# Three-block model on one core: half of a convolution on GpSimd, a bias flipped on TensorE, and swapped operands in a small MLP

## The chip, the cores and the metric

The kernel runs on one NeuronCore of a Trainium2 chip. Its five engines are TensorE (PE; its weight loads are shown as PEld), VectorE (DVE), ScalarE (ACT), GpSimd (POOL) and SyncE (SP). The metric is the device time of one execution in microseconds (us), here the median of three.

## What is computed

The reference is a transformer-like model on 256 tokens of width 1024, in float32: a first block (ffn, mixer, cross attention, ffn) and two more (ffn, pool, cross, ffn; ffn, nsa, cross, ffn) with RMS norms. Three pieces matter here:

```python
# mixer: causal depthwise convolution of width 4 over 2048 channels, then SiLU
y = lax.conv_general_dilated(u, w[:, None, :], window_strides=(1,), padding=[(CONV_WIDTH - 1, 0)],
                             dimension_numbers=('NWC', 'WIO', 'NWC'), feature_group_count=u.shape[-1])
xbc = jax.nn.silu(y + b)
...
# mixer: differential attention, 8 heads, a learned bias by relative position
rel = k_pos[None, :] - q_pos[:, None]
bias = jnp.transpose(rel_bias[rel_bucket(rel)], (2, 0, 1))
logits = logits + bias[None, :, None]
...
# nsa: 60 blocks (4 heads x 15) of 32 tokens x 64, through a small MLP, for keys and for values
blk = (a[:, :, cmp_idx] + pos).reshape(B, G, n_cmp, NSA_CMP_BLOCK * dh)
return jax.nn.gelu(blk @ w1) @ w2
```

## The kernel before

The activations lie transposed in SBUF, features on partitions, 256 tokens along the free dimension. All weights stream from HBM as 299 tiles of 128x2048. SyncE loads tile after tile into three `raw` buffers. ACT copies each into `w_hi` in a rounded format (L1066), DVE forms `w_lo` = raw - w_hi (L1513); this pair is called the split of a tile, and there are three buffers of it as well. PE forms every product as three matmuls, hi x hi, hi x lo, lo x hi (`mm3`, L505 to L507). A projection (`proj`) takes one tile, 48 matmuls of 256 columns, into one of four PSUM banks (4 to 7); DVE or ACT evacuates the bank and releases it through `bank_free`. Every engine runs a program written out by hand in order, and semaphores tie them together. `evacuate` ends with `next_split`, so the split of the tile three further on stands right behind each evacuation in the queues of DVE and ACT. `chain` on an engine makes the next instruction wait for the one before.

*Convolution (mixer).* Eight projections, j = 0 to 7, give 2 x 128 channels each. For each DVE evacuates into `xp[:, j % 2]` (L1616), splits a tile (L1513), and does four taps for both channel halves c into `cv[:, j % 2]` (L1761, L1763). ACT applies SiLU (L1314) and raises `xbc_ready`; PE transposes four of the results (L795). Behind the last one ACT loads a table and forms decays, DVE forms products (L1775, L1779), and only then PE goes on with the recurrence (L807, L819 to L839). GpSimd has in this stage only the sums of the norm, two DMAs for the bias table, and small powers. The bias of the attention is a table of 8x384 written to HBM and read back by a DMA that shifts each partition by one element (`toep`, L483). As it lands, its rows stand in reversed order of the token.

*Attention (mixer).* To fit that order DVE writes q reversed in each half of 128 tokens (`evacuate_reversed`, L1603), and the transposed outputs are read reversed when they go back (`turn` with base = 4, L1144 and L1639). The order of PE is: four projections for q, `turn`, four for k, four for v, then `logits(0)`, which waits for the last evacuation of v by ACT. The attention runs over 16 units (head, half) through PE (L861), DVE (L1848, L1850), ACT (L1358), DVE (L1860), and PE (L877, L887).

*Compression (nsa).* `blk_parts(i)` holds the 60 blocks as columns, for keys (i = 0) and values (i = 1), in 16 steps of 128 rows. PE multiplies them with two tiles of w1 each: the blocks are the stationary operand (60 columns) and w1 the moving one (256 columns), so the hidden layer comes out as 60x256. ACT copies it to SBUF (L1405), PE transposes it in two pieces (L932), and ACT applies GELU (L1418).

Of the kernel before, what the change touches and what calls it, by code (L numbers as in the profile page):

```python
# [24 lines left out]
ALU = mybir.AluOpType  # L25
# [3 lines left out]
P = 128  # L29
# [94 lines left out]
def program(nc, weights, cols, consts, rows, dtw, w2c, relb, onehot, x_in, mems, out, toep):  # L124
# [3 lines left out]
    with ctx:  # L128
# [141 lines left out]
        up_scaled = sem("up_scaled")  # L270
        group_scaled = sem("group_scaled")
# [27 lines left out]
        hid_copied = sem("hid_copied")  # L299
        hid_turned = sem("hid_turned")  # L300
# [27 lines left out]
        bias_landed = sem("bias_landed")  # L328
        lam_ready = sem("lam_ready")
# [63 lines left out]
        def _(pool):  # L393
# [70 lines left out]
            for i, stage in enumerate(STAGES):  # L464
# [10 lines left out]
                if stage == "mixer":  # L475
# [4 lines left out]
                    pool.dma_start(toep, tab[0:DA_HEADS, 1, :]).then_inc(tab_stored, 16)  # L480
                    pool.wait_ge(tab_stored, 16)
# [18 lines left out]
        def _(pe):  # L500
# [263 lines left out]
            def mixer():  # L764
# [89 lines left out]
                pe.wait_ge(tlo_ready, KC * at.turn)  # L854

# [44 lines left out]
            def nsa():  # L900
# [11 lines left out]
                for i in range(2):  # L912
# [5 lines left out]
                    for half in range(2):  # L918
                        slot = at.tile % SPL
                        pe.wait_ge(lo_ready, at.tile + 1)  # L920
                        for t in range(8):
                            w, b = t * 256, (8 * half + t) * 60
                            last = mm3(PS[0:60, bank, 0:256], bh[:, b:b + 60], bl[:, b:b + 60],
                                       w_hi[:, slot, w:w + 256], w_lo[:, slot, w:w + 256],
                                       half == 0 and t == 0, half == 1 and t == 7)
                        last.then_inc(tile_used, 1)
                        at.tile += 1

                def turn_hidden(i):
                    pe.wait_ge(hid_copied, i + 1)  # L930
                    for c in range(2):
                        last = pe.transpose(PS[:, 1 + i, c * 64:c * 64 + 60],  # L932
                                            area(A_BLK, 2, 256)[0:60, i, c * P:(c + 1) * P], ident[0:60, 0:60])
                    last.then_inc(hid_turned, 1)

                turn_hidden(0)
# [4 lines left out]
                for j, rows_out in enumerate((False, True, False, True)):  # L941
                    next_proj("x", rows_out)
                    if j == 0:
                        turn_hidden(1)
# [115 lines left out]
        def _(act):  # L1060
# [71 lines left out]
            def turn(name, hi, base=0):  # L1132
                if at.tile:
                    act.wait_ge(tile_used, at.tile)
                for c in range(KC):
# [4 lines left out]
                    o, src = hi[:, c, :], PS[:, base + c // 2, (c % 2) * 256:(c % 2 + 1) * 256]  # L1140
                    if base:
                        o, src = (v.rearrange("p (m i) -> p m i", m=TT) for v in (o, src))
                        src = src[:, :, ::-1]
                    act.activation(o, src, ACT.Copy, scale=w).then_inc(thi_ready, 1)  # L1144
# [138 lines left out]
            def mixer():  # L1283
# [18 lines left out]
                for j in range(9):  # L1302
                    if j < 8:
                        evacuated()
                    if j >= 1:
                        i = j - 1
                        act.wait_ge(conv_done, i + 1)
                        if i < 4:
# [38 lines left out]
                for j in range(4):  # L1347
                    evacuate(v[:, :, j * 256:(j + 1) * 256])
                s, wT = area(A_S, 2, 2, S), area(A_WT, 2, 256)
# [35 lines left out]
            def nsa():  # L1385
# [16 lines left out]
                for i in range(2):  # L1402
                    next_split()
                    act.wait_ge(tile_used, at.tile + 1)
                    act.activation(area(A_BLK, 2, 256)[0:60, i, :], PS[0:60, 3 - 3 * i, 0:256], ACT.Copy  # L1405
                                   ).then_inc(hid_copied, 1)
                    next_split()

                def gelu(i):
                    act.wait_ge(hid_turned, i + 1)  # L1410
                    for c in range(2):
                        v = PS[:, 1 + i, c * 64:c * 64 + 60].rearrange("p (g n) -> p g n", g=NSA_KV)
# [7 lines left out]

                gelu(0)
                evacuated()
                gelu(1)
# [77 lines left out]
        def _(dve):  # L1501
# [94 lines left out]
            def evacuate_reversed(out, row):  # L1596

                dve.wait_ge(tile_used, at.tile + 1)
                b = at.proj % 4
                src = PS[:, 4 + b, :].rearrange("p (a b) -> p a b", a=2)  # L1600
                for t in range(TT):
                    w = slice(t * P, (t + 1) * P)
                    last = dve.tensor_tensor(out[:, :, w][:, :, ::-1], src[:, :, w],  # L1603
                                             row[:, w].unsqueeze(1).broadcast_to([P, 2, P]), ALU.mult)
                last.then_inc(bank_free[b], 1)
                at.proj += 1
                next_split()

# [21 lines left out]
            def turn(name, hi, lo, base=0):  # L1630
                for c in range(KC):
# [3 lines left out]
                    o, src, h = lo[:, c, :], PS[:, base + c // 2, (c % 2) * 256:(c % 2 + 1) * 256], hi[:, c, :]  # L1635
                    if base:
                        o, src, h = (v.rearrange("p (m i) -> p m i", m=TT) for v in (o, src, h))
                        src = src[:, :, ::-1]
                    dve.scalar_tensor_tensor(o, src, w, h, ALU.mult, ALU.subtract).then_inc(tlo_ready, 1)  # L1639
# [68 lines left out]
            def mixer():  # L1708
# [41 lines left out]
                for j in range(8):  # L1750
                    p = at.proj
# [3 lines left out]
                    dve.wait_ge(bank_free[p % 4], p // 4 + 1)  # L1755
                    for tap in range(CONV_W):
                        for c in range(2):
                            w = column("conv_w", tap * 16 + 2 * j + c)
                            o, u = cv[:, j % 2, c, :], xp[:, j % 2, c, tap:tap + S]
# [491 lines left out]
```

## Time and profile before

| | |
|---|---|
| median of three runs | 2095.59 us (2095.15 to 2096.96) |
| profiled execution: own time, span | 2095.15 us, 2093.4 us |
| PE busy | 1945.1 us, 93% of the span, 15432 instructions |
| DVE busy | 1223.2 us, 58% |
| ACT busy | 886.9 us, 42% |
| POOL busy | 128.5 us, 6% |
| mean granted clock of PE | 0.957 of full speed |

Busy time is that of instructions on the engine. The granted clock of PE is 1.00 at 2.4 GHz and 0.50 at 1.2 GHz. An engine with a high share bounds the kernel only where it is the one that the others wait for, so the stages that the diff touches are read one by one.

### The profile page before, as it was taken

Reading aid. Unit: us, or ns where it says so; the run is one execution under the profiler, and the core shown is the slowest. Engines: PE = TensorE matmul, PEld = TensorE weight load, DVE = VectorE, ACT = ScalarE, POOL = GpSimd, SP = SyncE. Lnnn points to the kernel's source line nnn. Section 1 sums busy time; section 2 is a strip of 40 time slices with the busy share of each in tenths; the row PEclk is TensorE's granted clock in tenths of the full one; section 3 lists DMA queues with packets and bytes.
Section 4 is the critical chain, followed back from the end, with each engine's and each line's share of the span. In section 5 each row is a group of like instructions: output and inputs, shape, how many; then the busy total and the mean of one; then the engine's idle time right before and its main releaser. Section 6 shows DMA issues by size and latency. Waiting matters only on the chain.

```text
span 2093.4 us, 36703 instructions
## 1 busy us (share of the span) xinstructions
PE 1945.1 (93%) x15432; PEld 1890.1 (90%) x15438; DVE 1223.2 (58%) x1382; ACT 886.9 (42%) x1134; POOL 128.5 (6%) x148
## 2 busy tenths in 40 slices
PE   6999977979999999899949999999999799999997
PEld 6999976959999999899949999999999768999997
DVE  5565594665655555655575555565555686546555
ACT  4343441353534333433434443343344465344333
POOL 2020100000101000300030100010001001000001
PEclk9999997968999999999969999999999899999999
DMA  6555340522444445455514344445554312444542
GB/s 232 224 186 179 126 161 9 193 81 101 161 143 158 183 180 181 144 183 184 184 48 162 141 181 180 180 164 180 182 184 179 142 61 82 163 150 165 186 180 100
DMA packets 45678, 324.70 MB, mean 155 GB/s; under 512 B 5149, under 2 KB 5285, under 8 KB 6672
## 3 DMA queue, kind: packets, MB, share of 16 engines
q1 hardware_dynamic: 44352, 316.56, 42.3%
q0 software_dynamic: 1232, 6.77, 0.9%
q8 instruction: 72, 1.18, 0.2%
q14 instruction: 22, 0.18, 0.0%
HBM read 322.25 MB, written 1.06 MB: 154 GB/s over the span
## 4 chain that ended last, share of the span: by engine, by line
PE 84%; DVE 9%; ACT 3%; issue 2%; POOL 1%; DMA 0%; POOLq 0%; DVEq 0%; SPq 0%; ACTq 0%
PE PS L505 26%; PE PS L506 25%; PE PS L507 25%; ACT w_hi L1066 2%; DVE w_lo L1513 1%; DVE xT_lo L1534 1%; DVE arena L1763 1%; PE PS L666 1%; PE PS L684 1%; POOL acc L425 1%; DVE x L1576 1%; PE PS L986 1%; PE PS L834 1%; PE PS L1022 1%; PE PS L1005 0%
## 5 line engine op out<-in xcount | busy, mean ns | idle before, releaser
L1513 DVE TENSOR_TENSOR w_lo<-raw,w_hi 128x2048 fp32r<-128x2048 f32 x299 | 687.6, 2300 | 492.6 <-ACT w_hi L1066 492.5
L1066 ACT ACTIVATE w_hi<-raw 128x2048 fp32r<-128x2048 f32 x299 | 572.0, 1913 | 884.2 <-PE PS L507 883.8
L505 PE MATMUL PS<-xT_hi,w_hi 128*128 128x256 f32 x2704 | 780.8, 289 | 44.9 <-DVE xT_lo L1534 28.6
L506 PE MATMUL PS<-xT_lo,w_hi 128*128 128x256 f32 x2704 | 771.4, 285 | 0.0
L507 PE MATMUL PS<-xT_hi,w_lo 128*128 128x256 f32 x2704 | 771.1, 285 | 0.0
L505 PEld LDWEIGHTS PS<-xT_hi,w_hi 128*128 128x128 f32 x2704 | 525.4, 194 | 52.9 <-issue 40.7
L506 PEld LDWEIGHTS PS<-xT_lo,w_hi 128*128 128x128 f32 x2704 | 525.8, 194 | 0.5
L507 PEld LDWEIGHTS PS<-xT_hi,w_lo 128*128 128x128 f32 x2704 | 525.3, 194 | 0.0
L505 PE MATMUL PS<-h_hi,w_hi 128*128 128x256 f32 x1248 | 358.4, 287 | 15.5 <-DVE x L1576 15.4
L506 PE MATMUL PS<-h_lo,w_hi 128*128 128x256 f32 x1248 | 356.0, 285 | 0.0
L507 PE MATMUL PS<-h_hi,w_lo 128*128 128x256 f32 x1248 | 355.8, 285 | 0.0
L505 PEld LDWEIGHTS PS<-h_hi,w_hi 128*128 128x128 f32 x1248 | 242.2, 194 | 17.7 <-DVE x L1576 17.6
L507 PEld LDWEIGHTS PS<-h_hi,w_lo 128*128 128x128 f32 x1248 | 242.5, 194 | 0.0
L506 PEld LDWEIGHTS PS<-h_lo,w_hi 128*128 128x128 f32 x1248 | 242.2, 194 | 0.2
L505 PE MATMUL PS<-mT_hi,w_hi 128*128 128x256 f32 x384 | 110.6, 288 | 3.6 <-DVE x L1576 3.6
L507 PE MATMUL PS<-mT_hi,w_lo 128*128 128x256 f32 x384 | 108.9, 284 | 0.0
L506 PE MATMUL PS<-mT_lo,w_hi 128*128 128x256 f32 x384 | 108.9, 284 | 0.0
L1654 DVE TENSOR_TENSOR arena<-PS,rrow 128x512 f32<-128x512 f32 x66 | 45.6, 691 | 98.0 <-PE PS L507 98.0
L1649 DVE TENSOR_TENSOR arena<-PS,rrow 128x512 f32<-128x512 f32 x66 | 45.6, 691 | 90.8 <-PE PS L507 89.8
L425 POOL TENSOR_TENSOR acc<-arena 128x256 f32<-128x256 f32 x13 | 11.1, 852 | 1330.3 <-ACT arena L1088 1330.3
L505 PEld LDWEIGHTS PS<-mT_hi,w_hi 128*128 128x128 f32 x384 | 74.1, 193 | 4.3 <-DVE x L1576 4.0
L505 PE MATMUL PS<-w_hi,mT_hi 128*128 128x256 f32 (+1 forms) x224 | 66.1, 295 | 12.7 <-DVE mT_lo L1957 12.7
(268 smaller groups left out, 2023.4 us busy)
## 6 DMA issues: line engine op xcount, KB each, us to landing
raw<-weights SPq DMA_DIRECT2D x299, 1024.0 KB, 4.8
arena<-mems POOLq DMA_DIRECT2D x5, 1024.0 KB, 6.4
x<-x_in SPq DMA_DIRECT2D x2, 512.0 KB, 4.4
arena<-toep POOLq DMA_DIRECT2D x1, 1024.0 KB, 6.2
out<-x SPq DMA_DIRECT2D x4, 256.0 KB, 2.6
con<-consts SPq DMA_DIRECT2D x1, 498.0 KB, 9.6
arena<-dtw SPq DMA_DIRECT2D x1, 256.0 KB, 11.6
arena<-w2c POOLq DMA_DIRECT2D x2, 128.0 KB, 4.3
```

Of the source, the lines that this page charges most:

```text
L425: last = pool.tensor_tensor(acc[:, 0, :], sq[:, 0, :] if c == 1 else acc[:, 0, :], sq[:, c, :], ALU.add)
L505: pe.matmul(out, lh, rh, start=start, stop=False, skip_group_check=True)
L506: pe.matmul(out, lh, rl, start=False, stop=False, skip_group_check=True)
L507: return pe.matmul(out, ll, rh, start=False, stop=stop, skip_group_check=True)
L666: last = pe.matmul(PS[:, b, t * S:(t + 1) * S], q[:, 2 * h + c, t * P:(t + 1) * P], k[:, 2 * h + c, :], start=c == 0, stop=c == 1, skip_gr ...
L684: last = pe.matmul(PS[:, b, c * S:(c + 1) * S], v[:, m, at0:at0 + P], wT[:, h % 2, m, :], start=m == 0, stop=m == 1, skip_group_check=True)
L834: last = pe.matmul(PS[:, j % 2, r * 64:(r + 1) * 64], seg[:, j % 2, r, :], xdt[:, m, h * 64:(h + 1) * 64], start=True, stop=True, skip_gro ...
L986: pe.matmul(o[:, :, 0:nk], q[64 * a:64 * a + 64, c, t * P:(t + 1) * P], kk[64 * a:64 * a + 64, c // 2, :, 0:nk], start=True, stop=False, s ...
L1066: act.activation(w_hi[:, slot, :], raw[:, raw_slot, :], ACT.Copy).then_inc(hi_ready, 1)
L1513: dve.tensor_tensor(w_lo[:, slot, :], raw[:, raw_slot, :], w_hi[:, slot, :], ALU.subtract).then_inc(lo_ready, 1)
L1649: dve.tensor_tensor(gate[:, p], PS[:, 4 + 2 * p, :].rearrange("p (a b) -> p a b", a=2), row2, ALU.mult).then_inc(silu_in, 1)
L1654: dve.tensor_tensor(hid[:, p], PS[:, 5 + 2 * p, :].rearrange("p (a b) -> p a b", a=2), row2, ALU.mult).then_inc(up_scaled, 1)
```

## The change

1. The convolution is divided: DVE keeps channel half 0, GpSimd does half 1 with a multiply and an add for each tap. GpSimd waits for the evacuation (`bank_free`) and for the SiLU two rounds back; DVE's evacuation from j = 2 on waits until GpSimd has finished round j - 2; ACT's SiLU waits for both.
2. q is no longer reversed, nor are the outputs. Instead PE multiplies the bias (128x2048) with a flipped identity, four fp32 matmuls of 512 columns into banks 0 to 3, and ACT copies it back to its place. PE and DVE wait for that copy ahead of the attention.
3. In the hidden layer of the compression w1 becomes the stationary operand (two halves of 128 columns) and the blocks the moving one (60 columns). The result comes out transposed, so the copy and the transposes go, and GELU reads it directly.

```diff
--- before.py
+++ after.py
@@ gpsimd, stage mixer, behind the store of the bias table
+                    xp, cv = area(A_XP, 2, 2, S + 3), area(A_CV, 2, 2, S)
+                    for j in range(8):
+                        pool.wait_ge(bank_free[j % 4], j // 4 + 2)
+                        if j >= 2:
+                            pool.wait_ge(xbc_ready, j - 1)
+                        o, t = cv[:, j % 2, 1, :], area(A_XDT, 2, S)
+
+                        def tap(dst, k):
+                            w, u = column("conv_w", k * 16 + 2 * j + 1), xp[:, j % 2, 1, k:k + S]
+                            if k == 0:
+                                chain(pool.tensor_scalar(dst, u, w, column("conv_b", 2 * j + 1), ALU.mult, ALU.add))
+                            else:
+                                chain(pool.tensor_scalar(dst, u, w, None, ALU.mult))
+
+                        tap(o, 0)
+                        tap(t[:, 0, :], 1)
+                        chain(pool.tensor_tensor(o, o, t[:, 0, :], ALU.add))
+                        tap(t[:, 1, :], 2)
+                        chain(pool.tensor_tensor(o, o, t[:, 1, :], ALU.add))
+                        tap(t[:, 0, :], 3)
+                        pool.tensor_tensor(o, o, t[:, 0, :], ALU.add).then_inc(conv_pool_done, 1)
                     pool.wait_ge(tab_stored, 16)
@@ vector, mixer(), convolution loop
                 for j in range(8):
+                    if j >= 2:
+                        dve.wait_ge(conv_pool_done, j - 1)
                     p = at.proj
                     evacuate(xp[:, j % 2, :, 3:S + 3], rrow[:])
...
+                    o = cv[:, j % 2, 0, :]
                     for tap in range(CONV_W):
-                        for c in range(2):
-                            w = column("conv_w", tap * 16 + 2 * j + c)
-                            o, u = cv[:, j % 2, c, :], xp[:, j % 2, c, tap:tap + S]
...
+                        w = column("conv_w", tap * 16 + 2 * j)
+                        u = xp[:, j % 2, 0, tap:tap + S]
@@ scalar, mixer()
                         act.wait_ge(conv_done, i + 1)
+                        act.wait_ge(conv_pool_done, i + 1)
@@ tensor, mixer(), ahead of the attention's logits
                 pe.wait_ge(tlo_ready, KC * at.turn)
+                pe.wait_ge(bias_landed, 16)
+                for b in range(4):
+                    last = pe.matmul(PS[:, b, :], con[:, K_FLIP:K_FLIP + P], area(A_BIAS, 4, 512)[:, b, :],
+                                     start=True, stop=True)
+                last.then_inc(bias_flipped, 1)
+                pe.wait_ge(bias_ready, 1)
@@ scalar, mixer(), behind the evacuations of v
+                act.wait_ge(bias_flipped, 1)
+                act.activation(area(A_BIAS, 4, 512), PS[:, 0:4, :], ACT.Copy).then_inc(bias_ready, 1)
@@ vector, mixer(): q, and the wait ahead of the attention
                 for j in range(4):
-                    evacuate_reversed(pair(q, j), rrow[:])
+                    evacuate(pair(q, j), rrow[:])
...
-                dve.wait_ge(bias_landed, 16)
+                dve.wait_ge(bias_ready, 1)
@@ scalar, turn(); the same three lines go in turn() of vector
-                    o, src = hi[:, c, :], PS[:, base + c // 2, (c % 2) * 256:(c % 2 + 1) * 256]
-                    if base:
-                        o, src = (v.rearrange("p (m i) -> p m i", m=TT) for v in (o, src))
-                        src = src[:, :, ::-1]
-                    act.activation(o, src, ACT.Copy, scale=w).then_inc(thi_ready, 1)
+                    act.activation(hi[:, c, :], PS[:, base + c // 2, (c % 2) * 256:(c % 2 + 1) * 256], ACT.Copy,
+                                   scale=w).then_inc(thi_ready, 1)
@@ tensor, nsa()
-                        for t in range(8):
-                            w, b = t * 256, (8 * half + t) * 60
-                            last = mm3(PS[0:60, bank, 0:256], bh[:, b:b + 60], bl[:, b:b + 60],
-                                       w_hi[:, slot, w:w + 256], w_lo[:, slot, w:w + 256],
-                                       half == 0 and t == 0, half == 1 and t == 7)
+                        for hc in range(2):
+                            for t in range(8):
+                                w, b = t * 256 + hc * P, (8 * half + t) * 60
+                                last = mm3(PS[:, bank, hc * 64:hc * 64 + 60],
+                                           w_hi[:, slot, w:w + P], w_lo[:, slot, w:w + P],
+                                           bh[:, b:b + 60], bl[:, b:b + 60],
+                                           half == 0 and hc == 0 and t == 0, half == 1 and t == 7)
...
-                def turn_hidden(i):
-                    pe.wait_ge(hid_copied, i + 1)
-                    for c in range(2):
-                        last = pe.transpose(PS[:, 1 + i, c * 64:c * 64 + 60],
-                                            area(A_BLK, 2, 256)[0:60, i, c * P:(c + 1) * P], ident[0:60, 0:60])
-                    last.then_inc(hid_turned, 1)
-
-                turn_hidden(0)
...
-                        turn_hidden(1)
@@ scalar, nsa()
                 for i in range(2):
                     next_split()
                     act.wait_ge(tile_used, at.tile + 1)
-                    act.activation(area(A_BLK, 2, 256)[0:60, i, :], PS[0:60, 3 - 3 * i, 0:256], ACT.Copy
-                                   ).then_inc(hid_copied, 1)
-                    next_split()
-
-                def gelu(i):
-                    act.wait_ge(hid_turned, i + 1)
                     for c in range(2):
-                        v = PS[:, 1 + i, c * 64:c * 64 + 60].rearrange("p (g n) -> p g n", g=NSA_KV)
+                        v = PS[:, 3 - 3 * i, c * 64:c * 64 + 60].rearrange("p (g n) -> p g n", g=NSA_KV)
...
                     last.then_inc(cmp_ready, 1)
-
-                gelu(0)
+                    next_split()
                 evacuated()
-                gelu(1)

```

## Rows read from the trace of the kernel before

**Rows 1.** The chain that ended last, by engine (the page).
```profile
PE 84%; DVE 9%; ACT 3%; issue 2%; POOL 1%; DMA 0%; POOLq 0%; DVEq 0%; SPq 0%; ACTq 0%
```

**Rows 2.** Windows: us, busy by engine (instructions), PE clock, DMA share, GB/s.
```profile
288.00:294.00 6.00, 6.00 (x52) 6.00 (x52) 5.89 (x11) 2.83 (x4) 0.00 (x0) 1.00 0.49 178
```

**Rows 3.** Timeline of DVE in the convolution: start, us, engine, line, operation.
```profile
257.15 0.69 DVE L1616 TENSOR_TENSOR arena<-PS,rrow 128x512 f32<-128x512 f32 x1 [5.38 <-PE PS L507]
...
289.49 0.69 DVE L1616 TENSOR_TENSOR arena<-PS,rrow 128x512 f32<-128x512 f32 x1
290.09 2.28 DVE L1513 TENSOR_TENSOR w_lo<-raw,w_hi 128x2048 fp32r<-128x2048 f32 x1
...
293.06 2.71 DVE L1763 SCALAR_TENSOR_TENSOR arena<-arena,col 128x256 f32<-128x256 f32 x6
...
305.45 2.71 DVE L1763 SCALAR_TENSOR_TENSOR arena<-arena,col 128x256 f32<-128x256 f32 x6
```

**Rows 4.** Timeline behind the convolution, PE and ACT.
```profile
299.46 0.60 PE L801 MATMUL PS<-con,arena 128*128 128x128 f32 x4
...
308.19 0.63 ACT L1314 ACTIVATE arena<-arena 128x512 f32<-128x512 f32 x1 [5.56 <-DVE arena L1763]
...
313.70 3.75 PE L807 MATMUL PS<-arena 128*128 128x256 f32 x8 [13.64 <-DVE arena L1779]
```

**Rows 5.** Groups of POOL by line and form: count, busy us, mean ns, idle before.
```profile
L414 POOL TENSOR_SCALAR sums<-sums 128x16 f32<-128x16 f32 x1 | 0.3, 260 | 118.3 <-DVE sums L1867 118.3
...
L441 POOL TENSOR_SCALAR stat<-stat 128x2 f32<-128x2 f32 x1 | 0.2, 228 | 0.1
```

**Rows 6.** Timeline of POOL and of DVE in the first ffn stage.
```profile
110.58 0.75 POOL L456 TENSOR_TENSOR acc<-arena 128x256 f32<-128x256 f32 x1
...
117.53 2.67 POOL L456 TENSOR_TENSOR acc<-arena 128x256 f32<-128x256 f32 x1
...
116.22 3.38 DVE L1513 TENSOR_TENSOR w_lo<-raw,w_hi 128x2048 fp32r<-128x2048 f32 x1
```

**Rows 7.** Timeline of POOL at the start of the mixer stage.
```profile
214.22 5.20 POOL L425 TENSOR_TENSOR acc<-acc,arena 128x256 f32<-128x256 f32 x6
```

**Rows 8.** Timeline at the entry to the attention, PE and DVE.
```profile
431.13 0.93 PE L861 MATMUL PS<-arena 64*128 64x128 f32 x8 [1.19 <-ACT arena L1203]
...
432.70 2.29 DVE L1513 TENSOR_TENSOR w_lo<-raw,w_hi 128x2048 fp32r<-128x2048 f32 x1 [3.46 <-ACT w_hi L1066]
434.92 0.42 DVE L1848 SCALAR_TENSOR_TENSOR arena<-PS,arena 128x256 f32<-128x256 f32 x1
```

**Rows 9.** Timeline of PE in the first cross stage; group of an ACT copy.
```profile
564.54 1.89 PE L666 MATMUL PS<-arena 128*128 128x256 f32 x8
...
L1328 ACT ACTIVATE arena<-PS 128x1024 f32<-128x1024 f32 x1 | 1.0, 1023 | 6.5 <-PE PS L807 6.5
```

**Rows 10.** Timeline of PE and windows in the compression of the nsa stage.
```profile
1644.63 0.47 PE L505 MATMUL PS<-w_hi,mT_hi 128*60 128x256 f32 x1 [12.68 <-DVE mT_lo L1957]
...
1658.41 0.33 PE L932 MATMUL PS<-con,arena 60*128 60x60 f32 x2
...
1644.60:1649.90 5.30, 5.27 (x25) 5.27 (x26) 1.42 (x3) 0.00 (x0) 0.00 (x0) 0.50 0.00 0
1650.20:1658.20 8.00, 8.00 (x71) 8.00 (x69) 5.12 (x3) 5.86 (x4) 0.00 (x0) 1.00 0.33 115
```

**Rows 11.** Small projections: timeline of PE in nsa, windows around both.
```profile
1613.42 0.19 PE L505 MATMUL PS<-dtw_hi,xT_hi 128*128 128x48 f32 x1
...
1618.70 0.36 PE L505 MATMUL PS<-xT_hi,w_hi 128*128 128x256 f32 x1
...
243.80:247.40 3.60, 3.60 (x18) 3.60 (x18) 1.78 (x1) 1.07 (x3) 0.00 (x0) 0.50 0.24 55
249.00:253.80 4.80, 4.80 (x23) 4.80 (x24) 2.35 (x11) 1.40 (x2) 0.58 (x1) 0.50 0.20 81
...
1619.40:1622.60 3.20, 3.20 (x17) 3.20 (x16) 0.00 (x0) 0.00 (x0) 0.00 (x0) 0.50 0.77 315
```

More of the change, by code:

```diff
@@ L270, in program @@
         up_scaled = sem("up_scaled")
+        conv_pool_done = sem("conv_pool_done")
         group_scaled = sem("group_scaled")
@@ L298, in program @@
         cmp_ready = sem("cmp_ready")
-        hid_copied = sem("hid_copied")
-        hid_turned = sem("hid_turned")
         blk_full = sem("blk_full")
@@ L328, in program @@
         bias_landed = sem("bias_landed")
+        bias_flipped = sem("bias_flipped")
+        bias_ready = sem("bias_ready")
         lam_ready = sem("lam_ready")
@@ L1594, in statistic @@
                 at.stat += 1
[L1596 to L1607, printed above, removed]
             def evacuate(out, row, factor=None, split_next=True):
@@ L1634, in turn @@
                     w = column(name, c) if name != "subln2" else subln2
[L1635 to L1639, printed above, removed]
+                    dve.scalar_tensor_tensor(lo[:, c, :], PS[:, base + c // 2, (c % 2) * 256:(c % 2 + 1) * 256], w,
+                                             hi[:, c, :], ALU.mult, ALU.subtract).then_inc(tlo_ready, 1)
                 at.turn += 1
@@ L1755, in mixer @@
                     dve.wait_ge(bank_free[p % 4], p // 4 + 1)
+                    o = cv[:, j % 2, 0, :]
                     for tap in range(CONV_W):
-                        for c in range(2):
-                            w = column("conv_w", tap * 16 + 2 * j + c)
-                            o, u = cv[:, j % 2, c, :], xp[:, j % 2, c, tap:tap + S]
-                            if tap == 0:
-                                last = dve.tensor_scalar(o, u, w, column("conv_b", 2 * j + c), ALU.mult, ALU.add)
-                            else:
-                                last = dve.scalar_tensor_tensor(o, u, w, o, ALU.mult, ALU.add)
+                        w = column("conv_w", tap * 16 + 2 * j)
+                        u = xp[:, j % 2, 0, tap:tap + S]
+                        if tap == 0:
+                            last = dve.tensor_scalar(o, u, w, column("conv_b", 2 * j), ALU.mult, ALU.add)
+                        else:
+                            last = dve.scalar_tensor_tensor(o, u, w, o, ALU.mult, ALU.add)
                         if tap < CONV_W - 1:
```

## The prediction

> **What bounds the kernel now.** I read the chain of waits by engine first [rows 1]: TensorE (PE) owns 84% of it, VectorE (DVE) 9%, so an edit elsewhere pays only where PE stands still or where the work is PE's. I then read the timelines of the three places that the diff touches.
>
> *Convolution.* DVE is full and PE is too [rows 2]: 5.89 and 6.00 us of 6.00. The DVE timeline gives its round [rows 3]: evacuation at 289.49, split of a weight tile (w_lo) at 290.09, tap 0, six multiply-adds from 293.06 (2.71 us for six), next round at 295.69, so 6.2 us a round against some 5.6 us for PE's 48 matmuls (52 in 6.00 us). The first evacuation starts at 257.15, the last convolution ends at 305.45 + 2.71 = 308.16. PE finished the eighth tile at 299.46 and its next large work, L807, began at 313.70 after 13.64 us of waiting [rows 4]; between lie SiLU (308.19), a copy, a table load and two VectorE products. So the end of the last convolution sets the end of this stage, one for one.
>
> *Entry to the attention.* PE does logits 0 and 1 from 431.13, but DVE is still splitting a tile until about 434.92, when the first L1848 begins [rows 8]. So DVE covers some 3.3 us of PE here. ScalarE (ACT) is through with its part of that split when DVE's begins, at 432.70.
>
> *Hidden layer of the compression (nsa).* PE has the path alone: 96 matmuls of 256 columns from 1644.63 to 1658.41, 13.8 us, the first 25 at half clock (0.50, the 1.2 GHz level), the rest at 1.00 [rows 10].
>
> **The change part by part.**
>
> *1. Half of the convolution to GpSimd (POOL).* Per round DVE loses one of two tap-0 and three of six multiply-adds; it keeps 0.6 + 2.2 + about 2.0 us (four dependent operations, no partner to fill the wait between them), 4.8 us, and no longer bounds. POOL gets seven dependent operations on 128x256: four tensor_scalar, three adds. An add of this shape takes 0.75 alone [rows 6]. Six in a row, each with its semaphore step and with one small two-operand DVE operation beside it, took 5.20, or 0.87 each [rows 7]: 0.12 more per operation. A tensor_scalar of 256 elements is not in the trace. Below it is bounded by the smallest one, 0.23 (2 elements); the step from 2 to 16 elements, 0.228 to 0.260 [rows 5], carried on to 256 gives 0.81. One input less to read than the add at 0.75 speaks for less than that, so I take 0.60.
>
> Then contention. POOL's add took 0.75 at 110.58 and 2.67 at 117.53, while DVE's split (two operands in SBUF) ran from 116.22 for 3.38 instead of 2.3 [rows 6]. One split costs POOL 1.9 us, and there is one in every round. Round of POOL: 3 x 0.75 + 4 x 0.60 + 7 x 0.12 + 1.92 = 7.4 us. It starts when the first evacuation ends, 257.84: eight rounds end at 317.2. Against 308.16 that is **+9.0**. The double buffers let PE and the weight splits run ahead (PE's transposes of unit 3 need its SiLU, at 257.84 + 4 x 7.4 + 0.7 = 288.1, a microsecond or two behind PE's own pace; PE would stand idle from 299.46 anyway), so only the tail counts. Ends: with 0.23 the round is 5.9, and then the last tile decides, 299.46 + 0.7 + 5.9 = 306.1, **-2.1**; with 0.81 it is 8.2, **+15.6**, and if the three multiply-adds of DVE block POOL for their whole 0.48 each as well, 9.7 and **+27**.
>
> The Trainium skill (GPSIMD Engine Reference, Key points) says that GpSimd shares its SBUF interfaces with VectorE and contends with instructions of two SBUF inputs; by the row above the trace agrees (0.75 becomes 2.67). The same page (Engine selection, and Elementwise) calls one-input operations roughly line-rate, 512 elements in 769 ns; an estimate from that page, 0.38 for 256, would make the round 6.5 and the part about +2. No row here shows a large one.
>
> *2. The reversal of q goes, the bias is flipped instead.* The reversed evacuation is two DVE operations where one of 128x512 (0.69, [rows 3]) replaces them; both lie behind PE's projections, and the copies of the second turn keep their shape. I cost these at nothing; PE's 100% busy there hides them. Added on PE ahead of logits(0): four fp32 matmuls of 512 columns. Eight records of 256 columns at L666, started back to back, take 1.89 [rows 9], 0.24 each with the tail of the last one in it, 0.21 without; four matmuls are eight records of twice 0.21, 3.4 us. Then ACT copies four banks, 128x2048; its 128x1024 copy took 1.02 [rows 9], so 1.9 to 2.0. ACT is free from 432.7, before the flip ends. So: 431.13 + 3.5 = 434.6, copy to 436.6, logits(0) 0.5, DVE's first unit at 437.1 instead of 434.92: **+2.2**. Of the 5.9 us added on PE's path, 3.3 were covered by DVE's split and the rest pays. What queues behind PE's wait for the copy is every logit, and DVE and ACT wait for those. Low end 1.8; at half clock the flip costs 3.4 more, 5.6. The transfer that lands the bias waits for the gating in POOL's queue as before; POOL's convolution work stands ahead of it there, but so does the convolution ahead of the gating, and the turn and eight projections of k and v (46 us of PE) come behind it.
>
> *3. Hidden layer with operands swapped.* 96 matmuls of 256 columns become 192 of 60, each with 128 columns of weights to load. The nearest rows are the small projections [rows 11]: 48 matmuls 128x48 from 1613.42 to 1618.70 at full clock, 0.110 each; of 128x16, 18 started in 3.60 us at clock 0.50, about 0.21 each. A matmul of 256 columns costs the same 0.21 at 0.50 (25 in 5.3 us, [rows 10]) and 0.113 at 1.00 (71 in 8.00). So fewer columns buy nothing: each matmul with its own 128-column weights costs the same, and there are twice as many. The second fact is the clock: in both runs of narrow matmuls, back to back with no idle, it was lost, inside the run of 16 columns (0.50 from 243.80) and right behind that of 48 (0.50 from 1619.40), and after the first run 4.8 us of wide ones still ran at 0.50 (249.00 to 253.80). Here the narrow run begins at 0.50 already, after 12.7 us of idle PE. I therefore take 0.50 for all of it: 192 x 0.213 = 40.9, against 13.8: +27.1. The wide projection behind it then starts cold: 23 matmuls in 4.8 us [rows 11] instead of 23 x 0.12 = 2.8, +2.0. Four transposes (two sets, about 0.3 each by [rows 10]) with their copies go: -0.6. The copies and the table load of ACT lay beside PE before and do now. **+28.5**. If the clock rises after the usual 5.3 us: 25 x 0.213 + 167 x 0.111 = 23.8, so +10.0 - 0.6 = +9.4.
>
> The Trainium skill (TensorE: Matmul & The Clock Gate, Back-to-back issue gap) gives 1 to 64 columns some 60 cycles (about 25 ns), and for load-and-matmul pairs of 128 columns about 81 ns. By its first figure 192 would cost an estimated 4.8 us, a gain; the rows at 0.110 and 0.21, each with its weight load, speak against it.
>
> *Sum*: 9.0 + 2.2 + 28.5 = 39.7 on the profiled execution's own 2095.15 (span 2093.4 and 1.75 around it), 2134.9. That execution lies 0.4 below the median of 2095.59, which is noise. I say 2135.
>
> **Rivals.**
> *Clock comes back in the hidden layer.* For it: 60 columns are more than 48, and with 256 columns it rose at 1650. Against: narrow runs let it fall even from 1.00. 9.0 + 2.2 + 9.4 = 20.6: 2116.
> *POOL keeps pace with PE.* tensor_scalar at 0.23 to 0.4 us. For it: one input only. Against: the split's 1.9 in every round. -2.1 + 2.2 + 28.5: 2124.
> *POOL is slower still.* tensor_scalar at 0.8, or blocking by the multiply-adds too. 15.6 to 27 for that part: 2141 to 2153.
> *Narrow matmuls priced by their columns (the other side).* If 60 columns cost 60/256 of a wide one, 0.050 at half clock and 0.028 at full: 106 in the first 5.3 us, 86 x 0.028 = 2.4, 7.7 against 13.8, with the transposes -6.7. Alone, with the other parts as forecast, it gives +4.5, 2100; it ends faster by 0.2% (4.2 us) only from a convolution part of +0.3 downward, at best 2089. The spacing of 0.110 at 48 columns speaks against it.
>
> **How the numbers follow.** Forecast 0.60, clock comes back 0.12, POOL keeps pace 0.10, POOL slower 0.15, columns 0.03. The likeliest case has its own range of 2128 to 2142. The 8-in-10 range reaches over both middle rivals and most of the slow one, 2116 to 2150. Measurement tells 0.2% (4.2 us) from no change; faster 0.02, same 0.03, slower 0.95: only the last rival leaves the slow side.
>
> **What the profile of the changed kernel would show.** Right: POOL's adds and tensor_scalars back to back from 258 to about 317, rounds near 7.4, DVE with idle time ahead of its evacuations released by POOL, L807 near 323; the first L1848 2.2 us later behind the v projection than before; the hidden layer some 41 us long, its matmuls 0.21 apart, granted clock 0.50 throughout. Wrong if: the rounds of POOL are under 6 us; the clock is 1.00 in the hidden layer; the 60-column matmuls start less than 0.1 apart; or the first part's delay is made up in the recurrence behind it, where clock changes fall at other moments (that stage ran partly at either level), which I price at nothing on average and some 3 us either way.

## The result, and the profile after

The changed kernel took 2145.6 us (median of four runs, 2144.03 to 2148.95), the kernel before 2096.28 on the same chip (2095.15 to 2101.38): ratio 1.0232, 95% interval 1.0218 to 1.0247, slower by some 49 us. The forecast was 2135, with a range of 2116 to 2150. The profiled execution took 2144.08 with a span of 2142.3, 48.9 above the span before.

The page of the changed kernel, the first lines of its busy times and of its chain of waits:

```profile
PE 1983.8 (93%) x15532; PEld 1927.1 (90%) x15538; DVE 1218.2 (57%) x1346; ACT 887.5 (41%) x1133; POOL 188.2 (9%) x204
...
PE 84%; DVE 7%; POOL 4%; ACT 3%; issue 2%; DMA 0%; POOLq 0%; DVEq 0%; SPq 0%; ACTq 0%
```

PE is 39 us busier though it got only 100 more instructions, and POOL has come onto the chain with 4%, where it had 1% [rows 1]. The shares say that both happened, not where. For that the same events are laid side by side in both traces (of two line numbers the first is that of the kernel before, the one behind "after" that of the changed kernel; the forecast is the prediction's sum up to that place):

| event | before | after | shift | forecast |
|---|---|---|---|---|
| first evacuation of the convolution (DVE) | 257.15 | 257.15 | 0 | 0 |
| first large matmul behind it (PE, L807, after L829) | 313.70 | 327.58 | +13.9 | +9.0 |
| first scores of the mixer's attention (DVE L1848, after L1846) | 434.92 | 451.40 | +16.5 | +11.2 |
| hidden layer starts (PE) | 1644.63 | 1661.96 | +17.3 | +11.2 |
| first matmul with the hidden values (PE, L955, after L975) | 1671.2 | 1717.3 | +46.1 | +39.7 |
| first values of the nsa attention (PE, L1022, after L1042) | 1701.1 | 1749.8 | +48.7 | +39.7 |
| end of the span | 2093.4 | 2142.3 | +48.9 | +39.7 |

*Convolution.* POOL's timeline in two of its eight rounds, one beside a split of DVE and the last, which has none:

```profile
300.07 0.72 POOL L492 TENSOR_SCALAR arena<-arena,col 128x256 f32<-128x256 f32 x1
300.88 0.92 POOL L494 TENSOR_SCALAR arena<-arena,col 128x256 f32<-128x256 f32 x1
301.88 0.74 POOL L498 TENSOR_TENSOR arena<-arena 128x256 f32<-128x256 f32 x1
302.72 0.93 POOL L494 TENSOR_SCALAR arena<-arena,col 128x256 f32<-128x256 f32 x1
303.73 2.26 POOL L500 TENSOR_TENSOR arena<-arena 128x256 f32<-128x256 f32 x1
306.09 0.92 POOL L494 TENSOR_SCALAR arena<-arena,col 128x256 f32<-128x256 f32 x1
307.10 0.84 POOL L502 TENSOR_TENSOR arena<-arena 128x256 f32<-128x256 f32 x1
307.94 0.72 POOL L492 TENSOR_SCALAR arena<-arena,col 128x256 f32<-128x256 f32 x1
...
315.80 0.71 POOL L492 TENSOR_SCALAR arena<-arena,col 128x256 f32<-128x256 f32 x1
...
319.43 0.72 POOL L500 TENSOR_TENSOR arena<-arena 128x256 f32<-128x256 f32 x1
320.25 0.92 POOL L494 TENSOR_SCALAR arena<-arena,col 128x256 f32<-128x256 f32 x1
321.26 0.72 POOL L502 TENSOR_TENSOR arena<-arena 128x256 f32<-128x256 f32 x1
```

DVE's timeline of the same stage:

```profile
284.29 0.69 DVE L1615 TENSOR_TENSOR arena<-PS,rrow 128x512 f32<-128x512 f32 x1 [1.01 <-POOL arena L502]
...
303.12 2.29 DVE L1525 TENSOR_TENSOR w_lo<-raw,w_hi 128x2048 fp32r<-128x2048 f32 x1 [2.16 <-ACT w_hi L1086]
305.32 0.82 DVE L1759 TENSOR_SCALAR arena<-arena,col 128x256 f32<-128x256 f32 x1
306.18 2.05 DVE L1761 SCALAR_TENSOR_TENSOR arena<-arena,col 128x256 f32<-128x256 f32 x3
308.15 0.68 DVE L1615 TENSOR_TENSOR arena<-PS,rrow 128x512 f32<-128x512 f32 x1
...
324.95 1.23 DVE L1773 TENSOR_TENSOR arena<-arena,small 128x1024 f32<-128x1024 f32 x1 [8.56 <-ACT small L1344]
```

PE's:

```profile
327.58 2.90 PE L829 MATMUL PS<-arena 128*128 128x256 f32 x6 [17.85 <-DVE arena L1777]
```

POOL works back to back: 300.07 to 307.94 is a round of 7.9 us, against DVE's 6.2 before [rows 3]; the last, alone, takes 6.2 (315.80 to 321.98). Its add at L500 takes 2.26 where it meets the split of 303.12, and 0.72 in the last round. DVE is no longer the bound: it waits 1.01 for POOL once, 0.5 to 2.3 us in each round for ACT's half of the split, and is through with its own half at 316.1. The last tile's convolution now ends at 321.98 instead of 308.16, and the 13.64 us that PE waited [rows 4] are 17.85.

*Entry to the attention.* All engines, from the end of the v projection (L1220 evacuates its last bank):

```profile
445.15 3.67 PE L879 MATMUL PS<-arena,con 128*128 128x512 f32 x8 [1.30 <-ACT arena L1220]
...
448.86 1.88 ACT L1368 ACTIVATE arena<-PS 128x2048 f32<-128x2048 f32 x1 [2.27 <-PE PS L879]
...
450.79 0.93 PE L889 MATMUL PS<-arena 64*128 64x128 f32 x8 [1.97 <-ACT arena L1368]
...
451.40 0.42 DVE L1846 SCALAR_TENSOR_TENSOR arena<-PS,arena 128x256 f32<-128x256 f32 x1 [2.49 <-PE PS L889]
```

Flip, copy, logits, scores, one behind the other: 445.15 to 451.40. DVE has finished its split at 448.9 and waits 2.49 more. Before, that split was what ended last [rows 8].

*Hidden layer of the compression.* PE's timeline at its start and its end:

```profile
1661.96 0.42 PE L527 MATMUL PS<-mT_hi,w_hi 128*128 128x60 f32 x1 [12.68 <-DVE mT_lo L1955]
1662.20 0.40 PE L528 MATMUL PS<-mT_lo,w_hi 128*128 128x60 f32 x1
1662.42 0.40 PE L529 MATMUL PS<-mT_hi,w_lo 128*128 128x60 f32 x1
...
1702.74 0.40 PE L529 MATMUL PS<-mT_hi,w_lo 128*128 128x60 f32 x1
1702.95 0.56 PE L527 MATMUL PS<-xT_hi,w_hi 128*128 128x256 f32 x1
```

and windows over it and behind it (columns as in [rows 2]; the clock is the last column but two):

```profile
1665.00:1675.00 10.00, 10.00 (x48) 10.00 (x49) 0.54 (x1) 2.53 (x2) 0.00 (x0) 0.50 0.01 2
1690.00:1700.00 10.00, 10.00 (x49) 10.00 (x48) 2.29 (x1) 1.91 (x1) 0.00 (x0) 0.50 0.28 102
1705.00:1710.00 5.00, 5.00 (x32) 5.00 (x31) 2.29 (x1) 0.60 (x1) 0.00 (x0) 0.67 0.10 26
1710.00:1715.00 5.00, 5.00 (x44) 5.00 (x44) 3.58 (x5) 2.24 (x3) 0.00 (x0) 1.00 0.43 184
1722.30:1725.70 3.40, 3.40 (x18) 3.40 (x18) 2.33 (x4) 0.00 (x0) 0.00 (x0) 0.54 0.52 166
```

Narrow matmuls start every 0.213 us for 41.0 us, 192 of them, with the clock at 0.50 (the 1.2 GHz level) although PE is never idle; it comes back only some 5 us into the wide matmuls of the next projection. At 1722.3 it falls again for 3.4 us, in a stretch where the kernel before, 46 us earlier, had stayed at 1.00 (from 1650 to 1691).

### The profile page after: what moved, and what is told of

It reads as the page before. It is cut to its first block, busy times and chain, and to the rows that moved or that the text cites. A ratio compares the mean times of both kernels' runs of the same rounds, so it can differ in the third digit from the quotient of the medians.

```text
span 2142.3 us, 36941 instructions
## 1 busy us (share of the span) xinstructions
PE 1983.8 (93%) x15532; PEld 1927.1 (90%) x15538; DVE 1218.2 (57%) x1346; ACT 887.5 (41%) x1133; POOL 188.2 (9%) x204
## 4 chain that ended last, share of the span: by engine, by line
PE 84%; DVE 7%; POOL 4%; ACT 3%; issue 2%; DMA 0%; POOLq 0%; DVEq 0%; SPq 0%; ACTq 0%
PE PS L527 26%; PE PS L528 25%; PE PS L529 25%; ACT w_hi L1086 1%; POOL arena L494 1%; DVE w_lo L1525 1%; DVE xT_lo L1546 1%; PE PS L688 1%; PE PS L706 1%; POOL acc L426 1%; DVE x L1588 1%; PE PS L1006 1%; POOL arena L500 1%; PE PS L856 1%; PE PS L1042 1%
## 5 line engine op out<-in xcount | busy, mean ns | idle before, releaser
L527 PEld LDWEIGHTS PS<-xT_hi,w_hi 128*128 128x128 f32 x2704 | 528.4, 195 | 50.9 <-issue 40.9
L527 PE MATMUL PS<-h_hi,w_hi 128*128 128x256 f32 x1248 | 358.8, 287 | 15.4 <-DVE x L1588 15.4
L527 PE MATMUL PS<-mT_hi,w_hi 128*128 128x256 f32 (+1 forms) x448 | 136.9, 306 | 16.3 <-DVE mT_lo L1955 12.7
L528 PE MATMUL PS<-mT_lo,w_hi 128*128 128x256 f32 (+1 forms) x448 | 135.3, 302 | 0.0
L529 PE MATMUL PS<-mT_hi,w_lo 128*128 128x256 f32 (+1 forms) x448 | 135.3, 302 | 0.0
L527 PEld LDWEIGHTS PS<-mT_hi,w_hi 128*128 128x128 f32 x448 | 96.1, 215 | 17.2 <-DVE mT_lo L1955 12.9
L528 PEld LDWEIGHTS PS<-mT_lo,w_hi 128*128 128x128 f32 x448 | 96.1, 214 | 0.2
```

The source lines that it names most:

```text
L527: pe.matmul(out, lh, rh, start=start, stop=False, skip_group_check=True)
L528: pe.matmul(out, lh, rl, start=False, stop=False, skip_group_check=True)
L529: return pe.matmul(out, ll, rh, start=False, stop=stop, skip_group_check=True)
```

## The experiments

The first four take the change apart.

**e1: the convolution alone.** The flip and the compression part are undone; of what stays:

```diff
+                    for j in range(8):
+                        pool.wait_ge(bank_free[j % 4], j // 4 + 2)
...
-                        for c in range(2):
...
+                        act.wait_ge(conv_pool_done, i + 1)
```

> The kernel before with the divided convolution alone (edit 1). Theory A (GpSimd's chain of seven operations sets the stage): +13.9 us, 2110, L807 near 327.6, rounds of GpSimd 8.0 us. Rival B (the three edits delay each other, and part of the 13.9 comes from another edit): clearly under 12 or over 16.

Measured: 2109.63 against 2095.38 of the kernel before (13 runs), ratio 1.0064 [1.0047, 1.0080], +14.3. L807 began at 328.8 after a stage that itself began 1.4 later than before. The convolution's price is paid once, where the stage ends, and nothing behind gives it back.

**e2: the compression alone.**

```diff
-                            last = mm3(PS[0:60, bank, 0:256], bh[:, b:b + 60], bl[:, b:b + 60],
-                                       w_hi[:, slot, w:w + 256], w_lo[:, slot, w:w + 256],
...
+                                last = mm3(PS[:, bank, hc * 64:hc * 64 + 60],
+                                           w_hi[:, slot, w:w + P], w_lo[:, slot, w:w + P],
+                                           bh[:, b:b + 60], bl[:, b:b + 60],
```

> The kernel before with the swapped hidden layer alone (edit 3). Theory A (twice the matmuls at half clock, then a cold start of what follows, also in the attention of nsa): +29 for the hidden layer and the projection behind it, +31 to +33 in all, 2127 to 2129. Rival B (in the changed kernel the stage was hit by clock changes that fell differently because the stage began 17 us later): the hidden layer under 38 us, in all under +25.

Measured: 2127.15, ratio 1.0151 [1.0134, 1.0168], +31.8. The hidden layer starts 0.2 earlier than before and the first matmul with hidden values comes 28.5 later, so the part costs 28.7 at its place; the first values of the nsa attention come 31.2 later, 2.7 more one stage on, as in the whole change (28.8, then 2.6).

**e3: the flip alone.**

```diff
+                for b in range(4):
+                    last = pe.matmul(PS[:, b, :], con[:, K_FLIP:K_FLIP + P], area(A_BIAS, 4, 512)[:, b, :],
+                                     start=True, stop=True)
...
+                act.activation(area(A_BIAS, 4, 512), PS[:, 0:4, :], ACT.Copy).then_inc(bias_ready, 1)
```

> The kernel before with the flipped bias alone (edit 2). Theory A (5.6 us of flip and copy on the path, some 3 us under DVE's split): +2.6 us, 2098, the first unit of DVE 2.6 later. Rival B (unreversed accesses give time back elsewhere): 0 or a gain.

Measured: 2099.17 (10 runs), ratio 1.0014 [1.0002, 1.0027], +3.8. The first scores (L1848 before) came at 438.5, 3.6 later. PE finished the v projection 1.0 later than before (430.93 instead of 429.94, the starts of its next work less the waits of 1.30 and 1.19), so 2.6 are left for the flip, as expected and as in the whole change. The three parts alone add up to 14.3 + 31.8 + 3.8 = 49.9, the whole to 49.3: no interaction shows beyond what the medians scatter.

**e4: the compression with each 60 columns moved four times.** Is it the number of matmuls or the clock that costs? The moving operand is read four times over into 240 columns, the first 60 of which are used; matmuls and weight loads stay 192.

```diff
-                                last = mm3(PS[:, bank, hc * 64:hc * 64 + 60],
...
+                                four = [v[:, b:b + 60].unsqueeze(1).broadcast_to([P, 4, 60]) for v in (bh, bl)]
+                                o = PS[:, bank, hc * 256:hc * 256 + 240].rearrange("p (r n) -> p r n", r=4)
+                                last = mm3(o, w_hi[:, slot, w:w + P], w_lo[:, slot, w:w + P], four[0], four[1],
...
```

> Edit 3 alone again, but each of the 192 matmuls moves its 60 columns four times over (240 columns, into a wider stretch of the bank; only the first 60 results are used). Theory A (a matmul with its own 128-column weights costs the same from 16 to 256 columns, and what makes the narrow form dear is the clock): the same 0.21 apart at first, the clock returns after about 5 us, the hidden layer takes 24 us instead of 41, +10 to +12 us in all, 2106 to 2108; four times the streamed columns is 17 us faster or more. Rival B (the price is the number of matmuls or the columns, not the clock): 41 us or longer, +31 or more.

Measured: 2109.75, ratio 1.0068 [1.0051, 1.0085], +14.4 instead of +31.8. That is 2.4 above the +10 to +12 expected, and no trace shows why: the profiled execution, at 2105.23, was the fastest of four, the other three took 2108.9 to 2110.7. Windows of its hidden layer:

```profile
1644.00:1649.00 5.00, 5.00 (x24) 5.00 (x25) 1.37 (x3) 0.00 (x0) 0.00 (x0) 0.51 0.00 0
1649.00:1654.00 5.00, 5.00 (x47) 5.00 (x46) 0.00 (x0) 1.98 (x2) 0.00 (x0) 1.00 0.01 3
1654.00:1668.00 14.00, 14.00 (x126) 14.00 (x126) 6.88 (x3) 5.26 (x5) 0.00 (x0) 1.00 0.42 151
```

Four times the columns, and the layer takes 24.05 us (1643.97 to 1668.02) instead of 41.0. At 0.50 the spacing is the same 0.213 as with 60 columns; after 5 us the clock rises, and it is 0.113. So in these 192 matmuls the loss of the swap is made of two parts: 10 us for twice as many matmuls, and 17 us for the clock, which stayed low with 60 columns and rose with 240.

**e5: the convolution with GpSimd's multiplications as two operations.** POOL's multiply-only form took 0.92, longer than the multiply-and-add of the first tap (0.54 to 0.72). Is it the form?

```diff
-                                chain(pool.tensor_scalar(dst, u, w, None, ALU.mult))
+                                chain(pool.tensor_scalar(dst, u, w, 0.0, ALU.mult, ALU.add))
```

> The divided convolution alone, with the multiply of taps 1 to 3 on GpSimd written as a multiply and an add of zero. Theory A (in the changed kernel the multiply-only tensor_scalar took 0.92 us each and the multiply-and-add form 0.71 at 256 elements, so it is the form that costs): 0.2 us less on each of 24 operations, rounds of 7.4 instead of 8.0 us, +9 us over before instead of +14, 2104. Rival B (the 0.92 belongs to the taps' place in the round or to the shifted operand): no change, 2110.

Measured: 2106.57 against 2095.42 (27 runs), ratio 1.0050 [1.0035, 1.0065], +11.2. POOL's timeline in it:

```profile
302.31 0.72 POOL L502 TENSOR_TENSOR arena<-arena 128x256 f32<-128x256 f32 x1
303.02 0.72 POOL L492 TENSOR_SCALAR arena<-arena,col 128x256 f32<-128x256 f32 x1
303.84 0.53 POOL L494 TENSOR_SCALAR arena<-arena,col 128x256 f32<-128x256 f32 x1
304.45 0.78 POOL L498 TENSOR_TENSOR arena<-arena 128x256 f32<-128x256 f32 x1
305.32 0.48 POOL L494 TENSOR_SCALAR arena<-arena,col 128x256 f32<-128x256 f32 x1
305.89 0.72 POOL L500 TENSOR_TENSOR arena<-arena 128x256 f32<-128x256 f32 x1
306.71 2.40 POOL L494 TENSOR_SCALAR arena<-arena,col 128x256 f32<-128x256 f32 x1
```

It is the form: 0.48 to 0.54 instead of 0.92, a round of 6.9 instead of 7.9 (of the 10 us that 24 operations save at 0.42 each, 2.2 are lost again where they meet the splits), the last add ended at 314.85 and L807 began at 320.5, 8.3 before that of e1. The median fell by 3.1 only, so the expected 2104 was missed. The turn to the attention came 4.1 before that of e1: the recurrence gave 4.2 of the 8.3 back, with its clock at 0.67 from 330 to 350 where e1 had 0.80 and 1.00 in the two halves of that stretch (the same times, not the same instructions). The remaining 1.0 is within what the runs scatter. The split blocks the one-input form as well (2.40).

**e6 and e7: what binds the stage before?** The kernel before with the split of the last round put behind the convolution (e6), and the same with GpSimd doing half of rounds 1 and 4 alone, in the faster form (e7).

```diff
-                    evacuate(xp[:, j % 2, :, 3:S + 3], rrow[:])
+                    evacuate(xp[:, j % 2, :, 3:S + 3], rrow[:], split_next=j < 7)
...
+                next_split()
```

```diff
+        ON_POOL = (1, 4)
...
-                        for c in range(2):
+                        for c in range(1 if j in ON_POOL else 2):
```

> The kernel before, nothing on GpSimd, only the last round of the convolution: DVE does the convolution right behind the evacuation and the split of a weight tile behind that and the small copies. Theory A (the stage ends with the last convolution, one for one): the last convolution ends 2.2 us earlier, L807 too, 2093. Rival B (the late split delays something of its own): 0 or slower.

> The same, and GpSimd takes half of the convolution in rounds 1 and 4 alone (with multiply-and-add in each tap). Theory A (GpSimd's 7 to 8 us per round don't matter where it has three rounds for one, and DVE catches up with PE): evacuation 7 at 299.5 instead of 301.9, the last convolution ends near 303.8, L807 4.4 us earlier than before, 2091. Rival B (contention on the operands costs DVE what it saves): no better than the deferred split alone.

Measured, e6: 2094.64 (11 runs), ratio 0.9999 [0.9988, 1.0010]. L807 began at 311.6, 2.1 earlier, as expected; the recurrence gave 1.2 back, and the span ended 0.6 earlier (2092.8). DVE's end of the convolution does set the stage, but 2 us there are not seen in the median, and the expected 2093 was missed. e7: 2097.86 (11 runs), ratio 1.0007 [0.9996, 1.0018], no gain, where 2091 was expected. L807 came 1.5 earlier behind the first evacuation than in the kernel before, less than the 2.1 of e6. DVE's timeline in it:

```profile
266.14 0.68 DVE L1641 TENSOR_TENSOR arena<-PS,rrow 128x512 f32<-128x512 f32 x1
...
271.30 0.68 DVE L1641 TENSOR_TENSOR arena<-PS,rrow 128x512 f32<-128x512 f32 x1
272.50 2.29 DVE L1538 TENSOR_TENSOR w_lo<-raw,w_hi 128x2048 fp32r<-128x2048 f32 x1 [0.52 <-ACT w_hi L1089]
274.71 1.40 DVE L1788 TENSOR_SCALAR arena<-arena,col 128x256 f32<-128x256 f32 x2
276.15 2.71 DVE L1790 SCALAR_TENSOR_TENSOR arena<-arena,col 128x256 f32<-128x256 f32 x6
278.78 0.69 DVE L1641 TENSOR_TENSOR arena<-PS,rrow 128x512 f32<-128x512 f32 x1
```

The relieved round takes 5.16, the next one 7.48: it waits for ACT's half of the split, and its two first taps take 1.40 instead of 0.73, as POOL is still at work (in the rounds in which POOL stands idle the two take 0.73). One round saves 1.0 and the next loses 1.3 against 6.2. The eighth evacuation comes 45.2 after the start, before 44.7. So even where GpSimd is not the bound, its half buys DVE nothing here.

**e8: the small projections padded to 240 columns.** The kernel before, with the 16 columns moved 15 times and the 48 five times.

```diff
+                        r = 240 // n
+                        a, b = (v[:, k, col0:col0 + n].unsqueeze(1).broadcast_to([P, r, n]) for v in (dtw_hi, dtw_lo))
```

> The kernel before, but the small projections of 16 and 48 columns (96 matmuls in mixer and nsa) move their columns 15 and 5 times over, 240 in all; only the first ones are used. Theory A (narrow runs lose PE's clock, wide ones keep it, at the same price per matmul at full clock): the clock stays at 1.00 behind 243.6 and behind 1619.3; 17 + 24 + 24 matmuls and some 14 more at 0.12 instead of 0.21, -5 to -7 us, 2089 to 2090. Rival B (clock falls anyway, from other work): 0, or +0.5 by the wider matmuls.

Measured: 2095.67 (11 runs), ratio 1.0001 [0.9990, 1.0010]. Windows over the first of the two places, which stood at 0.50 in [rows 11]:

```profile
244.00:249.00 5.00, 5.00 (x38) 4.22 (x38) 3.68 (x11) 2.57 (x6) 0.00 (x0) 1.00 0.42 138
249.00:254.00 5.00, 5.00 (x44) 5.00 (x43) 1.85 (x6) 1.16 (x1) 0.58 (x1) 1.00 0.19 76
```

The clock never falls, and L807 came 4.3 earlier, the first matmul with hidden values 6.3 earlier; then the nsa attention gave 2.8 of it back, its clock being low from 1687 to 1697 where before it was 1.00 to 1691. In the profiled execution 3.4 are left, in the median nothing that can be told from no change, so the expected 2089 to 2090 was missed.

**e9: e6 and e8 together.** Both edits above on the kernel before, nothing of the change.

> The kernel before with the deferred split of the last convolution round and the small projections of 240 columns, both together. Theory A (both save time at their places, 2.2 and 4.3 + 2; what a clock change at another moment gives back later differs from run to run by 1 to 3 us): L807 6.5 us earlier in the profile, the median 2 to 5 us below before. Rival B (the whole gain is given back later, as either alone showed in its median): no difference that can be told.

Measured: 2089.81 (8 runs) against 2096.08 (12 runs), ratio 0.9971 [0.9961, 0.9982], 6.3 us faster, and faster than both kernels. L807 came 4.8 earlier (6.5 were expected), the turn 5.2, the hidden values 7.3, the nsa values 4.5, the end of the span 4.3. The median gained more than the 2 to 5 expected and more than the profiled execution shows. Why the two together are seen in the median when neither was alone is not shown.

**e10: the changed kernel, mended.** All three parts of the change, with e5's form and e4's 240 columns.

> The changed kernel whole, with two small mendings: multiply-and-add in the taps on GpSimd, and 240 moving columns in the hidden layer. Theory A (the three edits add up, and each mending saves in it what it saved alone, 3 and 17 to 20 us): 2122 to 2127, hidden layer 24 us. Rival B (the losses overlap in the whole kernel): under 2118 or over 2131.

Measured: 2118.62 (2117.89 to 2119.47), ratio 1.0111 [1.0095, 1.0126]: 27 us less than the change as it was made, still 22.5 more than before. The expected 2122 to 2127 was missed; the mendings saved more together than alone. The hidden layer took 24.2 us (1653.17 to 1677.33), as expected. L807 began at 320.6, where it began in e5; the hidden layer and the projection behind it took 36.1, in e4 36.0. These local costs repeat in another surrounding. The recurrence was 4.0 faster than in e5, with the same work in it and another clock; windows of 350 to 360 in e10 and then in e5:

```profile
350.00:360.00 10.00, 6.38 (x33) 5.62 (x32) 4.79 (x15) 1.26 (x2) 0.00 (x0) 0.78 0.00 0
```

```profile
350.00:360.00 10.00, 7.93 (x31) 7.28 (x32) 3.34 (x10) 0.90 (x2) 0.00 (x0) 0.50 0.00 0
```

## Why the prediction was right, and where it was not

The direction, the order of the three parts and their main mechanisms held; the sum fell 9 us short, 39.7 against 48.9 in the profiled executions. The measured 2145.6 lies within the wide range of 2116 to 2150, but above the 2128 to 2142 of the likeliest case, and within the 2141 to 2153 of the rival "POOL is slower still", which had a chance of 0.15. That rival's condition, a tensor_scalar at 0.8, is nearer to what was measured than the 0.60 chosen; that the wide range held owes something to having been stretched over that rival.

*Convolution, forecast +9.0, measured +13.9: the mis-sized term.* Its mechanism was as said: only the tail counts, and it is paid one for one (last convolution to L807: 5.5 before, 5.6 after). The step that failed is the price of 0.60 for a tensor_scalar. Taken at the mean of the undisturbed ones, the 24 multiply-only operations (0.92 to 0.98) took 7.9 more in sum; the eight first taps (0.54 to 0.72) 0.5 more; the 24 adds (0.72 to 0.87) 0.7 more. Against that the steps between the operations took 4.3 in sum, where 56 x 0.12 = 6.7 were forecast, and the eight operations that met a split took 1.5 to 2.1 longer each, 13.3 in sum, where 8 x 1.92 = 15.4 were forecast. 7.9 + 0.5 + 0.7 - 2.4 - 2.0 = 4.7, of the 4.8 by which the last convolution ended later than said (321.98, not 317.2). e5 shows the price of the form by itself. The upper price, 0.81, carried on from two small tiles, was nearer than the value chosen, and the ends for it, 0.23 and 0.81, did not hold 0.92, though the range of the part (-2.1 to +27) held +13.9. "One input less must be cheaper" was the wrong argument.

The Trainium skill (GPSIMD Engine Reference, Engine selection) calls one-input operations roughly line-rate. The estimate of 0.38 made from that page was too low for both forms: the two-operation form took 0.48 to 0.54, the one-operation form 0.92.

*Flip, forecast +2.2, measured +2.6 in the change and alone.* The four matmuls started their eight records 0.44 apart and took 3.67 together with the tail, the copy 1.88, and DVE's split ended 3.8 after the flip began (448.9). Of these the logits need 0.6 in either kernel (450.79 to 451.40 here), which leaves 3.2 of cover, where 3.3 were forecast.

*Hidden layer, forecast +28.5, measured +28.8 and 28.7 alone.* 192 matmuls at 0.213 at 0.50 throughout, 41.0 where 40.9 were forecast; the projection behind it starts cold and takes 14.4 instead of 12.5, 1.9 more. That the clock would stay down was taken from runs of 16 and 48 columns; e4 shows that it was the narrow columns, since 240 brought it back in the same place behind the same idle time. The rival by columns is refuted: 60 and 240 columns cost the same 0.213 at the 1.2 GHz level. One reading was loose: the matmuls of 256 columns in [rows 10] load 60 columns of weights, not 128 (0.117 apart in the timeline at 1.00); with 128 they are 0.12 apart. The sum does not rest on it. The Trainium skill (TensorE: Matmul & The Clock Gate, Back-to-back issue gap) gives such narrow matmuls some 60 cycles; with a weight load before each, no run here came near it.

*Between the parts, forecast nothing, measured +0.9 and +2.6.* The prediction allowed for 3 us either way in the recurrence; 0.9 came from between the mixer's attention and the hidden layer, and 2.6 from between the hidden values and the nsa attention, where the clock fell again after the hidden layer. That second one appears in e2 as well (2.7). But e8 and e9 lose 2.8 in the same place with the hidden layer of before, so it does not belong to the swap alone: it goes with the clock falling at another moment. What lets it fall at 1722.3, with PE busy throughout, was not tried and stays open. Forty matmuls of 64 and 32 columns lie just ahead (1717.34 to 1721.9), but the same forty lie at 1671.16 in the kernel before and no fall followed them there.

*Added up:* 13.9 + 2.6 + 0.9 + 28.8 + 2.6 = 48.8. Of the 9 us missed, 4.9 are the convolution, 3.5 the clock between the parts, 0.7 the other two.

## What to carry to other kernels

Handing half of a dependent chain to GpSimd can pay only if its round, priced with the neighbour's two-operand work in it, is shorter than the bound that it relieves, and e7 shows that even this need not be enough, as DVE's own instructions became slower beside it. Time each form of instruction by itself: one operation in a tensor_scalar on GpSimd cost nearly twice as much as two. Swapping operands so that fewer columns are moved bought nothing here, where each matmul loads its own 128 columns of weights, and the runs of narrow moving operands were also those in which the clock was lost or stayed low; reading the columns again up to 240 cost next to nothing (0.113 instead of 0.110) and kept or raised it. Savings of 2 and 4 us on the path were not seen in the median one at a time (e6, e8), where later stages gave 1.2 and 2.8 of them back; together they were (e9).

## What the runs showed of the hardware

- GpSimd, 128x256 float32: tensor_scalar with multiply alone 0.92, with multiply and an added 0.0 0.48 to 0.54, with multiply and an added column 0.54 to 0.72, add of two tensors 0.72 to 0.87. Any of them, when it meets DVE's split of 128x2048 (2.3 us), takes 1.5 to 2.1 longer. DVE pays less: its first tap took 0.40 to 0.41 with GpSimd idle and up to 0.83 beside it, one multiply-add 0.48 to 0.49 and up to 0.86 (median 0.66 in the changed kernel).
- TensorE in this format, with a weight load of 128 columns before each: at the 1.2 GHz level 0.213 apart for 60, 240 and 256 columns alike, at the 2.4 GHz level 0.110 for 48 [rows 11], 0.113 for 240 and 0.12 for 256. 192 matmuls of 60 columns without any idle time stayed at 1.2 GHz for 41 us; of 240 columns, 2.4 GHz came after 5. Padding projections of 16 and 48 columns to 240 kept 2.4 GHz where it had been lost.
- The level moves at other moments when the work ahead of it shifts, and stages with gaps then took 1 to 4 us more or less with the same instructions in them (recurrence: 4.2 in e5, 1.2 in e6; nsa attention: 2.8 in e8).
